# Gather of the last layer with its choices in pieces, and an expert loop with larger gate transfers and 48 kept gate rows

**Profiler page.** One profiled execution on the slowest core, in us unless ns is written; L12 is line 12 of the kernel. 1 busy time (PEld: TensorE's weight loads), 2 busy tenths in 40 slices (PEclk: granted clock), 3 DMA queues, 4 the chain that ended last, 5 costly groups with the idle time before them and its releaser, 6 DMA issues. The chain is left out here.

```text
span 1953.4 us, 24793 instructions; the slowest of 8 cores (1911.9 to 1953.4 us)
## 1 busy us (share of the span) xinstructions
PE 1636.7 (84%) x8809; PEld 1330.2 (68%) x8809; DVE 1373.7 (70%) x2381; ACT 803.7 (41%) x1242; POOL 312.3 (16%) x277
## 2 busy tenths in 40 slices
PE   2978778998897689999999999999979768664476
PEld 2756656778746679999999999999967556541111
DVE  5665765675988777787877878787566457675755
ACT  2222634433207645454454554544443356431111
POOL 0250020004318400000000000000004110044352
PEclk7989967998899989999999999999989879886688
DMA  9884354875250999999999999999267238568685
GB/s 272 234 219 126 96 185 138 260 226 103 89 180 1 257 261 271 247 259 229 228 219 224 230 216 230 232 217 231 62 204 218 81 104 273 202 202 308 229 275 203
DMA packets 267291, 392.69 MB, mean 201 GB/s; under 512 B 27073, under 2 KB 176865, under 8 KB 267041
## 3 DMA queue, kind: packets, MB, share of 16 engines
q1 hardware_dynamic: 215161, 319.25, 60.5%
q0 software_dynamic: 15120, 55.06, 8.2%
q10 hardware_dynamic: 36888, 16.80, 4.8%
HBM read 371.43 MB, written 21.71 MB: 201 GB/s over the span
## 5 line engine op out<-in xcount | busy, mean ns | idle before, releaser
L230 PE MATMUL ps_act<-h_hi,u_hi 128*128 128x256 f32 x1024 | 291.9, 285 | 18.0 <-DVE u_lo L2672 18.0
L231 PE MATMUL ps_act<-h_lo,u_hi 128*128 128x256 f32 x1024 | 292.1, 285 | 0.0
L232 PE MATMUL ps_act<-h_hi,u_lo 128*128 128x256 f32 x1024 | 292.0, 285 | 0.0
L244 ACT ACTIVATE w_high<-w_raw 128x2048 fp32r<-128x2048 f32 x93 | 178.4, 1921 | 239.0 <-PE proj_acc L232 109.8
L254 DVE TENSOR_TENSOR w_low<-w_raw,w_high 128x2048 fp32r<-128x2048 f32 x90 | 208.2, 2322 | 86.7 <-ACT w_high L244 53.7
L230 PEld LDWEIGHTS ps_act<-h_hi,u_hi 128*128 128x128 f32 x1024 | 198.5, 194 | 23.2 <-DVE u_lo L2672 18.4
L2691 DVE TENSOR_TENSOR v_lo<-gates_tile,v_hi 128x1024 fp32r<-128x1024 f32 x128 | 156.8, 1225 | 74.0 <-ACT v_hi L2651 73.7
L231 PEld LDWEIGHTS ps_act<-h_lo,u_hi 128*128 128x128 f32 x1024 | 198.7, 194 | 4.8
L230 PE MATMUL expert_acc<-v_hi,w_hi 128*128 128x512 f32 x512 | 200.9, 392 | 0.1
L231 PE MATMUL expert_acc<-v_lo,w_hi 128*128 128x512 f32 x512 | 200.7, 392 | 0.0
L232 PE MATMUL expert_acc<-v_hi,w_lo 128*128 128x512 f32 x512 | 199.2, 389 | 0.0
(11 more groups left out here) (398 smaller groups left out, 3290.9 us busy)
## 6 DMA issues: line engine op xcount, KB each, us to landing
w_raw<-w_in_in SPq DMA_DIRECT2D x64, 1024.0 KB, 9.2
gates_tile<-peer_u_in SPq DMA_DIRECT2D x512, 128.0 KB, 5.4
gates_tile<-peer_v_in SPq DMA_DIRECT2D x128, 512.0 KB, 6.1
w_raw<-w_mod_in SPq DMA_DIRECT2D x32, 512.0 KB, 4.3
gates_tile<-gate_scratch ACTq DMA_DIRECT2D x120, 128.0 KB, 5.8
w_raw<-w_branch_in SPq DMA_DIRECT2D x12, 1024.0 KB, 7.2
proj<-w_mod_in SPq DMA_DIRECT2D x16, 512.0 KB, 8.2
late_rows<-w_mod_in SPq DMA_DIRECT2D x16, 512.0 KB, 11.7
```

Source lines behind the costliest of these rows:

```text
L230: pe.matmul(out, ah, bh, start=first, stop=False, skip_group_check=True)
L231: pe.matmul(out, ah, bl, start=False, stop=False, skip_group_check=True)
L232: return pe.matmul(out, al, bh, start=False, stop=last, skip_group_check=True)
L244: act.activation(b.whi[:, n % b.spl, :], b.wraw[:, raw, :], ACT.Copy).then_inc(high, 1)
```

**Starting point.**

- time, median of 3 runs: 1957.75 us (1943.07 to 1958.0)
- the profiled execution: 1955.51 us; span of its slowest core, 3, 1953.4 us
- spans of the cores: 1911.9 to 1953.4 us
- TensorE busy in the span: 1636.7 us (84%)
- VectorE busy: 1373.7 us (70%)
- ScalarE busy: 803.7 us (41%)
- expert loop of core 3, first to last u_hi: 686.0 to 1400.4 us
- gather of core 3, first to last dot product: 1776.7 to 1941.5 us
- the 8 gathers met after choice 1, core 3: 1776.7 to 1793.3 us, 2.1 us each
- choice 3, core 3: 1838.7 to 1855.4 us
- waits of TensorE for u_lo in the loop: 18.0 us in 2, the longest 15.3

**Reference program.**

```python
def one(xt):
    t = xt.shape[0]
    q = (xt @ wq).reshape(t, PEER_HEADS, 2, PEER_DKEY // 2)
    s1 = jnp.einsum('thd,nd->thn', q[:, :, 0], subkeys[0]).astype(jnp.float32)
    s2 = jnp.einsum('thd,nd->thn', q[:, :, 1], subkeys[1]).astype(jnp.float32)
    v1, i1 = lax.top_k(s1, PEER_TOPK)
    v2, i2 = lax.top_k(s2, PEER_TOPK)
    cand = (v1[..., :, None] + v2[..., None, :]).reshape(t, PEER_HEADS, PEER_TOPK * PEER_TOPK)
    cidx = (i1[..., :, None] * PEER_NKEYS + i2[..., None, :]).reshape(t, PEER_HEADS, PEER_TOPK * PEER_TOPK)
    sc, pos = lax.top_k(cand, PEER_TOPK)
    ids = jnp.take_along_axis(cidx, pos, axis=-1)
    g = jax.nn.softmax(sc, axis=-1).astype(xt.dtype)
    ue = u_tab[ids]
    ve = v_tab[ids]
    a = jax.nn.gelu(jnp.einsum('thkd,td->thk', ue, xt))
    return jnp.einsum('thk,thkd->td', g * a, ve)
```

**Modification.** In the gather, choices 2 and 3 are cut in four pieces, with 2, 3, 3, 3 and 3, 4, 3, 3 gathers met between them, and the other 28 behind the last; ScalarE and TensorE follow the same order. Choice 1 comes alone, as choice 0.

In layer 0 the scratch holds, per tile and quarter, 16 KB in one piece for each partition. Four rows of gates are loaded by one transfer, two tiles for rows below 80, and from row 80 on only those of the first tile: the second tile's last 48 rows are multiplied straight out of SBUF, with a second VectorE instruction. The loads of v, the first gates and the store of the second tile's first quarter move from the gate stage into the loop's, the first two transposes of u from the loop into the gate stage. The steps of the next layer's modulation inside the loop start at row 28 and come every 5 rows (before: from row 18, every 6).

```diff
--- before.py
+++ after.py
@@ -1992,7 +1992,7 @@
 WINDOW = 32
 HALF = 2 * WINDOW
 
-MEET_AFTER = (0, 8, 10, GATHERS - 18)
+MEETS = {2: (2, 3, 3, 3), 3: (3, 4, 3, 3)}
 
 
 @contextmanager
@@ -2055,10 +2055,13 @@
             def part(i):
                 return slice(i * PART, i * PART + PART)
 
-            def gathers(i):
-
-                first = sum(MEET_AFTER[:i])
-                return range(first, first + MEET_AFTER[i])
+            def gathers(i, k):
+
+                counts = [n for j in sorted(MEETS) for n in MEETS[j]]
+                at = sum(len(MEETS[j]) for j in MEETS if j < i) + k
+                return range(sum(counts[:at]), sum(counts[:at + 1]))
+
+            last_gathers = range(sum(sum(n) for n in MEETS.values()), GATHERS)
 
             def wait_split(eng, n):
 
@@ -2132,11 +2135,18 @@
                 for c in (2, 3):
                     keep(c)
                     keep_turned(c)
-                for i in range(1, DECISIONS):
+                choice.exponentials(act, 1)
+                keep_part(1)
+                for i in range(2, DECISIONS):
+                    for k in range(3):
+                        for n in gathers(i, k):
+                            gelu(n)
                     choice.exponentials(act, i)
+                    for n in gathers(i, 3):
+                        gelu(n)
                     keep_part(i)
-                    for n in gathers(i):
-                        gelu(n)
+                for n in last_gathers:
+                    gelu(n)
                 warm_root(act, b)
 
             @block.vector
@@ -2217,9 +2227,19 @@
                 choose(0)
                 for n in (4, 5, 6, 7):
                     low_unit(dve, b, high, multiplied, split, n, ahead=NORM_AHEAD)
-                for i in range(1, DECISIONS):
-                    choose(i)
-                    meet(gathers(i))
+                choose(1)
+                for i in range(2, DECISIONS):
+                    meet(gathers(i, 0))
+                    best(i)
+                    meet(gathers(i, 1))
+                    choice.sums(dve, b, link, PER // 2 * i, PER // 2)
+                    meet(gathers(i, 2))
+                    choice.decide(dve, b, link, i)
+                    choice.second_keys(dve, i)
+                    meet(gathers(i, 3))
+                    choice.finish(dve, link, i)
+                    number(i)
+                meet(last_gathers)
                 dve.wait_ge(summed, GATHERS)
                 dve.wait_ge(dotted, GATHERS)
 
@@ -2331,9 +2351,12 @@
                 spread_group(0)
                 pe.wait_ge(q_kept, N)
                 spread_group(1)
-                for i in range(1, DECISIONS):
+                turn_part(1)
+                for i in range(2, DECISIONS):
+                    for k in range(4):
+                        add_up(gathers(i, k))
                     turn_part(i)
-                    add_up(gathers(i))
+                add_up(last_gathers)
 
             @block.gpsimd
             def _(pool):
@@ -2359,6 +2382,8 @@
 
 ROW_RING = 5
 GATE_RING = 8
+GATE_ROWS = 4
+KEPT_FROM = 80
 FIRST_TILE_PARTS = (ROW_RING * D, ROW_RING * D, GATE_RING * TOK, 2 * KD * P, 2 * TOK, 2 * TOK)
 
 
@@ -2376,14 +2401,14 @@
 
 def store_gates(b, eng, t, q, rows, gates_out):
 
-    eng.dma_start(b.gates[t].rearrange("i p n -> p i n")[:, 32 * q:32 * q + 32, :], rows).then_inc(gates_out[q], 16)
+    eng.dma_start(b.gates[t, q][:, 0:rows.shape[1], :], rows).then_inc(gates_out[q], 16)
 
 
 def gate_rows(b):
-    return first_tile_part(b, 2).rearrange("p (s t n) -> p s t n", s=GATE_RING, t=SLOT_TILES)
-
-
-def spread_gates(nc, b, gates_out, first_loads):
+    return first_tile_part(b, 2).rearrange("p (t s n) -> p t s n", s=GATE_RING, t=SLOT_TILES)
+
+
+def spread_gates(nc, b, gates_out, first_loads, u_in):
 
 
     GROUP = 4
@@ -2400,7 +2425,7 @@
     R1, R1A, R1P, R2 = 3, 2, 2, 4
     with ExitStack() as ctx:
         hots = lambda name, n: ctx.enter_context(sbuf(nc, name, [P, n, GROUP, NK], F32))
-        gm1_first = ctx.enter_context(sbuf(nc, "gates_tile_1_first", [P, QK, P], F32))
+        gm1_first = b.gm1_first = ctx.enter_context(sbuf(nc, "gates_tile_1_first", [P, QK, P], F32))
 
         kept_in = (((b.gm0, 0, NK),), ((gm1_first, 0, QK), (b.gm1, QK, NK)))
         away = ctx.enter_context(sbuf(nc, "distance", [P, GROUP, NK], F32))
@@ -2409,9 +2434,11 @@
         ps = ctx.enter_context(psum(nc, "ps_gates", [P, PS, 2, 512], F32))
         iota = b.cst[:, C_IO:C_IO + NK]
         with stage(nc, "first_made", "first_made_act", "first_made_pool", "second_made", "measured", "summed", "stored",
-                   "kept") as (
+                   "kept", "turned_early") as (
                 first_made, first_made_act, first_made_pool, second_made, measured, summed, stored,
-                kept), nc.Block() as block:
+                kept, turned_early), nc.Block() as block:
+            u, u_t = expert_rows(b)[0], first_tile_part(b, 3).rearrange("p (s n) -> p s n", s=2)
+
             def plain_first_rows(eng, rows, made, mine, ring, j):
 
                 g = mine[j]
@@ -2436,11 +2463,9 @@
                     store_gates(b, sp, 0, q, b.gm0[:, QK * q:QK * q + QK, :], gates_out)
 
                 for q in range(4):
-                    sp.wait_ge(gates_out[q], 16)
-                    first_loads(sp, q)
-
-                sp.wait_ge(stored, PAIRS)
-                store_gates(b, sp, 1, 0, gm1_first[:, :, :], gates_out)
+                    if quarter_rows(0, q):
+                        sp.wait_ge(gates_out[q], 16)
+                        first_loads(sp, q)
 
             @block.tensor
             def _(pe):
@@ -2507,7 +2532,7 @@
                 act.wait_ge(stored, PAIRS)
                 for q in range(4):
                     act.wait_ge(gates_out[q], 16)
-                act.activation(gate_rows(b)[:, :, 1, :], gm1_first[:, 0:GATE_RING, :], ACT.Copy).then_inc(kept, 1)
+                act.activation(gate_rows(b)[:, 1], gm1_first[:, 0:GATE_RING, :], ACT.Copy).then_inc(kept, 1)
 
             @block.vector
             def _(dve):
@@ -2527,17 +2552,35 @@
                     if g in first_by_dve:
                         plain_first_rows(dve, first, first_made, first_by_dve, R1, first_by_dve.index(g))
 
+                dve.wait_ge(gates_out[3], 16)
+                for e in range(2):
+                    dve.wait_ge(u_in[e], 64)
+                    turn_row(dve, u, u_t, e).then_inc(turned_early, 1)
+
+
+def turn_row(dve, u, u_t, e):
+
+    return dve.transpose(u_t[:, e % 2, :].rearrange("p (k m c) -> p m k c", m=4, c=32),
+                         u[:, e % ROW_RING, :].rearrange("p (m k c) -> p m k c", m=4, c=32))
+
+
+def load_first_gates(b, eng, done):
+
+    eng.dma_start(gate_rows(b)[:, 0], b.gates[0, 0][:, 0:GATE_RING, :]).then_inc(done, 16)
+
 
 def expert_rows(b):
 
     return [first_tile_part(b, i).rearrange("p (s d) -> p s d", d=D) for i in range(2)]
 
 
-def load_gates(b, eng, e, g_in, tiles=SLOT_TILES):
-
-    slot = e % GATE_RING
-    eng.dma_start(gate_rows(b)[:, slot, 0:tiles], b.gates.rearrange("t i p n -> i p t n")[e][:, 0:tiles])\
-        .then_inc(g_in[slot], 16)
+def load_gates(b, eng, e, g_in):
+
+    quarter, row, slot = e // 32, e % 32, e % GATE_RING
+    tiles = SLOT_TILES if e < KEPT_FROM else 1
+    eng.dma_start(gate_rows(b)[:, 0:tiles, slot:slot + GATE_ROWS, :],
+                  b.gates[0:tiles, quarter][:, :, row:row + GATE_ROWS, :].rearrange("t p i n -> p t i n"))\
+        .then_inc(g_in[slot // GATE_ROWS], 16)
 
 
 def load_u(b, a, l, eng, e, u_in):
@@ -2561,9 +2604,9 @@
 
     E = NK
     GATES_OUT = 16 * SLOT_TILES
-    quarter_of = [2 + 4 * q for q in range(3)]
-
-    turn_of = [quarter_of[-1] + 8 + 6 * n for n in range(len(EXPERT_STEPS))]
+    STORES = {2: (1, 0, 32), 12: (2, 32, KEPT_FROM - 32)}
+
+    turn_of = [28 + 5 * n for n in range(len(EXPERT_STEPS))]
     summing = turn_of[-1] + 2
     assert summing + 1 < E - 1
     with ExitStack() as ctx:
@@ -2586,18 +2629,24 @@
         acc = ps("expert_acc", [P, SLOT_TILES * 2, 512])
         pa = ps("ps_act", [P, 2, 512])
         pc = ps("ps_cols", [P, 512])
-        with stage(nc, *[f"part_in{j}" for j in range(EXPERT_RING)], "part_used", "columns", "columns_kept", "u_turned", "u_high", "u_low", "scored", "gelu_done", "weighed", "w_high",
+        with stage(nc, *[f"part_in{j}" for j in range(EXPERT_RING)], "part_used", "columns", "columns_kept", "g_first", "u_turned", "u_high", "u_low", "scored", "gelu_done", "weighed", "w_high",
                    "w_low", "v_high", "v_low", "summed", "last_summed", "gated", "added",
                    also=[*u_in, *v_in, *g_in, *gates_out]) as (
-                *part_in, part_used, columns, columns_kept, u_turned, u_high, u_low, scored,
+                *part_in, part_used, columns, columns_kept, g_first, u_turned, u_high, u_low, scored,
```

(70 more changed lines are left out.)

**Predicted.** The prediction took TensorE to bound layer 0's loop, and SyncE's load chain and VectorE's whole choices to delay the join and the gather. Sum: 1957.75 - 7 (join) - 14 (gather) = 1937 us, range 1919 to 1952.

**Outcome.** Run time went down by 1.4%.

The changed kernel takes 1923.87 us (median of 4 runs, 1914.21 to 1927.2) against 1953.98 (median of 4, 1943.07 to 1958.0): ratio 0.9856, 95% interval 0.9815 to 0.9897, so 20 to 36 us less. The profiled execution is the shortest of the four, 1914.21 us; the span of its slowest core, core 1, is 1912.6 us. In some executions, of whatever kernel, the cores of one die show a lower granted clock (0.78 against 0.92 in one of the kernel before, which took 2106.67 us); the ratios, and the means by core further down, leave these out.

What follows compares the result with a forecast made beforehand.

Steps and rivals of the forecast that it cites:

- The loop is bound by TensorE, and lighter gate traffic is worth nothing in it: Layer 0's expert loop: TensorE is busy all 200 us shown; fewer, larger gate transfers and 48 kept rows count for nothing.
- TensorE starts about 10 us sooner, of which 3 are lost again to late first gates: Join ahead of layer 0's expert loop: start about 10 us sooner, but later first gates hold VectorE; 7 us kept.
- the moved loads and transposes: Join of layer 0: taking peer_v and first-gate loads out of SyncE's chain and transposing two rows earlier starts TensorE sooner.
- Whole choices let the transfers run dry: Layer 1's gather: during a 19.1 us choice reading no gathered row, the ring of 12 fills and DMA share falls to 0.19.
- 24 instead of 18 gathers met before the end of the last choice leave six slots fewer to refill behind it: Layer 1's gather: the remaining 28 refill 16 slots instead of 22, at 3.2 us each, 19 us less.
- 19 us saved less 8 us lost: Layer 1's gather: 19 us less refilling, started 8 to 9 us later; gain 11 us, up to 20, taken as 14.
- 24 meetings at 2.1 us and 36 us for the choices: Layer 1's gather: with these costs the last choice ends at about 1864 instead of 1855.
- eight restarts cost 4 us each: Layer 1's gather: eight short pieces each restart VectorE, ScalarE, TensorE, costing 32 us, time 1968; slower given 0.05.
- 7 + 14 = 21 us: Whole kernel: 7 us gained at the join of layer 0 and 14 us in the gather of layer 1.

**Why the prediction was right, and which step of it was not.**

The forecast was 1937 us, 21 under before, in a range of 1919 to 1952; measured were 1923.87, and 20 to 36 us less by the ratio of 0.9856. The main cause of the gain is the gather with choices 2 and 3 cut in pieces, so that slots of the ring come free while VectorE chooses: alone, with the old numbers of gathers between the choices, it gave a ratio of 0.9906 (0.9864 to 0.9948), and with the new numbers 0.992 (0.9873 to 0.9967). The changes of layer 0 gave 0.996 (0.9931 to 0.9988) alone, by a shorter gap of TensorE between the gate stage and the expert loop.

- **The loop is bound by TensorE, and lighter gate traffic is worth nothing in it: right.** TensorE did 1282 matmuls in a stretch of 200 us, before 1283. With all of the lighter gate traffic but the loads ahead of the loop in their old order, the loop took 722.7 us; four kernels with the old traffic took 722.0 to 724.3.
- **TensorE starts about 10 us sooner, of which 3 are lost again to late first gates: right in size, but the reason given is only one of two.** Averaged over the cores the gap fell from 15.1 to 5.2 us and the loop grew from 722.6 to 726.2; VectorE waited 7.51 us for the first gates on core 3. The prediction gave the moved loads and transposes as the reason. Either half of the change is enough: with the new scratch layout and the old order of loads the gap was 6.4 us, as SyncE issued the four stores of gates in 3.1 us instead of 21.0; with the old layout and the new order it was 5.2. The two do not add. The first of these kernels also asked for the first gates by one request of 0.43 us instead of eight of 6.86 us together; by an estimate from core 3's issues that is worth about 3 of its 9 us, and no run took it back alone. And only the moved loads cost the loop its 3.6 us: without them it took 722.7 us. Net, the layout with the single request was worth 8.6 us of gap and loop (737.7 to 729.1), the move with the old layout 2.2 (to 735.5), and both 6.2 (to 731.5 in the kernel with layer 0 changed alone). These are single executions; four kernels with the old layer 0 gave 722.0 to 724.3 us for the loop, so a microsecond or two of them is not settled.
- **Whole choices let the transfers run dry: right for half of the cores.** On cores 0 to 3 the DMA idled 26.2 us in the gather and now 9.5, and the stretch from first request to last dot product fell from 202.4 to 181.6 us. On cores 4 to 7 it had idled 2.9 us, and the stretch went from 184.9 to 180.9. The prediction read core 3 alone, which was the slowest, and took it for all. That this did no harm was luck: the slowest core sets the time, and in all 27 executions of the kernel before that were compared core by core the slowest was one of cores 0 to 3.
- **24 instead of 18 gathers met before the end of the last choice leave six slots fewer to refill behind it: the step that failed.** To meet a gather is to take its dot products, which frees its slot in the ring of 12. The sum was 19 us saved less 8 us lost. With 11 and 13 gathers met in whole blocks, the same 24, the kernel took as long as before (ratio 1.0, 0.9962 to 1.0038), and the DMA of cores 0 to 3 idled 32.8 us. With the pieces and the old 18 it idled 10.1 us and the ratio was 0.9906. What counts is not how many gathers are met before the choice ends but that slots come free while it runs. A block hands back its slots ahead of the choice, GpSimd requests them at once, and on core 3 it then issued nothing for 10 us with the DMA at a share of 0.36.
- **24 meetings at 2.1 us and 36 us for the choices, 87 us in all: too slow.** Core 3 took 77.3 us for them, 1.3 less than the 78.6 us that it took before for six meetings fewer; with the pieces and the old 18 meetings it took 70.4. In a block VectorE waits at most of the meetings, for TensorE's next rows or a transfer; a piece of a choice is work that it does in that time. So the fear of the prediction, that eight restarts cost 4 us each, did not come true: the pieces took less time than the blocks.
- **The sum:** forecast 7 + 14 = 21 us; the medians are 30.1 us apart. That the touched stages gave 21.8 us in the mean of all cores is no test of it, since the two dies gained differently and the slower one sets the time. The means of the cores' spans in us over the executions of each kernel, and their difference to the kernel before on the same chip:

| what was changed | cores 0 to 3 | cores 4 to 7 |
|---|---|---|
| gather in pieces, new numbers | 1922.3, -16.2 | 1921.7, +0.8 |
| gather in pieces, old numbers | 1924.8, -16.3 | 1924.6, +2.2 |
| new numbers in whole blocks | 1938.3, -0.2 | 1922.6, +1.7 |
| layer 0 alone | 1931.4, -7.1 | 1914.0, -6.9 |
| everything (against all 27) | 1910.5, -29.1 | 1908.0, -13.5 |

So layer 0 was worth its 7 us on both dies, and the gather 16 us and not 14, on cores 0 to 3 alone. The whole is 6 and 7 us more than its parts on the two dies. No run explains that; in the profiled execution 6.0 us lie ahead of the gate stage, where the code is the same, and that execution was the shortest of four.

SyncE issued the four stores of gates, 2 MB each, in 21.0 us in pieces of 512 bytes, 5.2 us each against a median of 16.8 from issue to landing, and in 3.1 us in pieces of 16 KB. The Trainium skill (DMA: Bandwidth & Descriptors, Issuing engines are not separate DMA queues) says that the time to initiate a transfer is usually small relative to the transfer; the stores in 16 KB pieces agree, those in 512 bytes do not.

What stays open is why the two dies differ. On cores 0 to 3 VectorE stands still inside a choice while the gathers run, between instructions of its own chain, and on cores 4 to 7 it does not: in all eight profiled kernels no idle time inside a choice was over 1.0 us there. The profile names no engine of the core as what ended the pauses below (remote). Core 3 and then core 4 of the kernel before, the same two instructions of choice 1:

```profile
1758.69 0.19 DVE L1771 TENSOR_TENSOR exps<-best_sums 128x32 f32<-128x32 f32 x1 [4.63 <-remote]
...
1763.06 0.17 DVE L1775 COPY index_steps<-key_index_f 128x2 f32<-128x2 f32 x1 [3.98 <-remote]
```

```profile
1734.81 0.19 DVE L1771 TENSOR_TENSOR exps<-best_sums 128x32 f32<-128x32 f32 x1
...
1735.23 0.17 DVE L1775 COPY index_steps<-key_index_f 128x2 f32<-128x2 f32 x1
```

With such pauses the first dot product came 37.0 us behind the first request on cores 0 to 3, against 25.7 us on cores 4 to 7. By 37.0 us the 12 slots are full and landed or nearly so (an estimate: 12 gathers of 1.05 MB at 327 GB/s are 38 us). That the later choices starve the DMA because VectorE starts so late fits these averages, but is not shown: no run took the pauses away.

**What to carry to other kernels.**

When one engine both frees the slots of a ring and has long work of its own, cut that work in pieces and free slots between them; freeing more slots ahead of the work did nothing here, where the ring was requested again at once and landed within the work. Read every core's DMA share in the stage before pricing such a change: here cores whose DMA idled for 3 us gained nothing by it, and those with 26 us or more gained 16; the slowest core decides. And where a barrier waits for the issuer of many small-piece transfers, larger contiguous pieces and fewer requests can free it nearly as well as moving requests behind the barrier does (a gap of 6.4 us against 5.2), without making the first consumer wait.

**What the runs showed of the hardware that was not expected.**

- With the scratch layout the issue time and the rate of a store changed. Core 3, storing the first tile's gates (8.4 MB in four requests), before in pieces of 512 bytes and after in pieces of 16 KB:

```profile
646.00:656.00 10.00, 7.91 (x62) 6.99 (x60) 10.00 (x27) 8.81 (x23) 6.01 (x5) 1.00 1.00 289
```

```profile
616.00:626.00 10.00, 9.18 (x72) 8.13 (x70) 9.79 (x25) 7.38 (x19) 9.09 (x7) 1.00 0.93 393
```

  The DMA engines are busy in both, and move 289 and 393 GB/s. The Trainium skill (DMA: Bandwidth & Descriptors, Specifications) gives 512 bytes as the smallest transfer at line rate and about 358 GB/s as what HBM allows one core; here pieces of 512 bytes stayed a quarter below those of 16 KB, and for that the measurement decides. The layout changed the addresses along with the length of the pieces, and no run separates the two. By the same row the second figure is half of what two cores share; the store passed it for 10 us, and what the other core moved in these 10 us is not on record.
- The same program behaves differently on the two dies in the gather: pauses of VectorE of 2 us and more inside its choices on most of cores 0 to 3 (15.0 us in four on core 3 before, the longest anywhere 7.9 us), none above 1.0 us inside the choices of cores 4 to 7, in all eight profiled kernels.
